# A Fourier mixing stage: half of the transform's columns, and channel and group weights merged on the chip

### What does this kernel compute?

```python
def fourier_mix(u, w_four):
    ug = u.reshape(B, N, N_FOURIER_GROUPS, FOURIER_GROUP_DIM).astype(jnp.float32)
    mixed = jnp.fft.fft2(ug, axes=(1, 3), norm='ortho').real.astype(u.dtype)
    return jnp.einsum('bngc,gcd->bngd', mixed, w_four).reshape(B, N, FOURIER_WIDTH)

attn = windowed_gqa_with_context(q, k, v, kc, vc, sink[i])
four = fourier_mix(u, w_fourier[i])
mix = jnp.concatenate([attn, four], axis=-1) @ w_out[i]
```

### Which lines change?

The token transform of real tokens has a cosine side that is even and a sine side that is odd in the output token, so only 129 cosine and 127 sine columns are multiplied (256 in place of 512). Channel matrix and group weights are multiplied with each other once for both layers, early in layer 0 (`merged_done`, `merged_ready`), into `cos_w` and `sin_w`; the two later steps of a call become one product of 129 columns and one of 127. ScalarE copies the transform's result and the sine products out of PSUM; VectorE adds and subtracts them with the cosine products in PSUM and writes the second half of the tokens in reverse order. `attention` begins on TensorE when the first two of the four j are written. The sine products use PSUM banks 6 and 7, so a later call also waits for the last outputs of the attention before it (`at_o`).

```diff
-    dft = np.concatenate([np.cos(turn), np.sin(turn)], 1).reshape(2, P, 2 * T).transpose(1, 0, 2).reshape(P, -1)
+    half = np.concatenate([np.cos(turn)[:, :EVEN], np.sin(turn)[:, 1:1 + ODD]], 1)
+    dft = half.reshape(2, P, T).transpose(1, 0, 2).reshape(P, -1)
...
             def fourier(call, l, which):            # ScalarE
                 for j in range(QT):
                     act.wait_ge(fo_dft, call * QT + j + 1)
-                    nc.scalar.copy(fu[:, j, :], ps[:, j, :]).then_inc(fo_fu, 1)
-                for j in range(QT):
-                    act.wait_ge(fo_ch, call * QT + j + 1)
-                    nc.scalar.copy(fm[:, j, :], ps[:, j, 0:T]).then_inc(fo_fm, 1)
-                for j in range(QT):
-                    act.wait_ge(fo_w, call * QT + j + 1)
-                    nc.scalar.copy(mixin[:, QT + j, token_cols(l, which)], ps[:, j, T:2 * T]).then_inc(fo_out, 1)
+                    nc.scalar.copy(fu[:, j, :], ps[:, j, 0:T]).then_inc(fo_fu, 1)
+                for n in range(2):
+                    js = slice(2 * n, 2 * n + 2)
+                    act.wait_ge(fo_sine, call * 2 + n + 1)
+                    nc.scalar.copy(odd[:, js, 0:ODD], ps[:, 6 + n, :].rearrange("p (a t) -> p a t", a=2)[:, :, 0:ODD])\
+                        .then_inc(fo_odd, 1)
...
+            def fourier(call, l, which):            # VectorE, ahead of its attention
+                at = token_cols(l, which).start
+                for n in range(2):
+                    js, to = slice(2 * n, 2 * n + 2), slice(QT + 2 * n, QT + 2 * n + 2)
+                    even = ps[:, js, 1:1 + ODD]
+                    dve.wait_ge(fo_odd, call * 2 + n + 1)
+                    dve.wait_ge(fo_cosine, call * 2 + n + 1)
+                    nc.vector.tensor_tensor(mixin[:, to, at + 1:at + 1 + ODD], even, odd[:, js, 0:ODD], ALU.add)
+                    nc.vector.tensor_tensor(mixin[:, to, at + T - 1:at + T // 2:-1], even, odd[:, js, 0:ODD],
+                                            ALU.subtract)
+                    ends = ps[:, js, 0:EVEN:T // 2]
+                    nc.vector.tensor_copy(mixin[:, to, at:at + EVEN:T // 2], ends).then_inc(fo_out, 1)
...
                         nc.vector.tensor_tensor(lo, ring_a[:, c % 2, t % 2], hi.bitcast(F32), ALU.subtract)\
                             .then_inc(a_used if t % 2 else first_even, 1)
+                        if t == 3:
+                            dve.wait_ge(merged_done, 1)
+                            for bank, merged in ((0, cos_w), (2, sin_w)):
+                                ins = nc.vector.tensor_copy(merged.rearrange("p (a b) c -> p a (b c)", a=2),
+                                                            ps[:, bank:bank + 2, :])
+                            ins.then_inc(merged_ready, 1)
...
             def fourier(call, l, which):            # TensorE
                 if call:
-                    pe.wait_ge(fo_out, call * QT)
+                    pe.wait_ge(fo_out, call * 2)
+                    pe.wait_ge(at_o, call * 8)
...
                 for j in range(QT):
                     for b in range(2):
-                        mm = nc.tensor.matmul(ps[:, j, :], u_tok[:, 2 * which + b, j * P:(j + 1) * P],
-                                              const1("dft")[:, b * 2 * T:(b + 1) * 2 * T], start=(b == 0), stop=(b == 1))
+                        mm = nc.tensor.matmul(ps[:, j, 0:T], u_tok[:, 2 * which + b, j * P:(j + 1) * P],
+                                              const1("dft")[:, b * T:(b + 1) * T], start=(b == 0), stop=(b == 1))
                     mm.then_inc(fo_dft, 1)
-                for j in range(QT):
-                    pe.wait_ge(fo_fu, call * QT + j + 1)
-                    nc.tensor.matmul(ps[:, j, 0:T], const1("chc"), fu[:, j, 0:T], start=True, stop=False)
-                    nc.tensor.matmul(ps[:, j, 0:T], const1("chs"), fu[:, j, T:2 * T], start=False, stop=True)\
-                        .then_inc(fo_ch, 1)
-                for j in range(QT):
-                    pe.wait_ge(fo_fm, call * QT + j + 1)
-                    nc.tensor.matmul(ps[:, j, T:2 * T], wfour[:, l * QT + j, :], fm[:, j, :], start=True, stop=True)\
-                        .then_inc(fo_w, 1)
+                for n in range(2):
+                    for j in (2 * n, 2 * n + 1):
+                        pe.wait_ge(fo_fu, call * QT + j + 1)
+                        mm = nc.tensor.matmul(ps[:, 6 + n, j % 2 * T:j % 2 * T + ODD], sin_w[:, l * QT + j, :], fu[:, j, EVEN:T],
+                                              start=True, stop=True)
+                    mm.then_inc(fo_sine, 1)
+                    for j in (2 * n, 2 * n + 1):
+                        mm = nc.tensor.matmul(ps[:, j, 0:EVEN], cos_w[:, l * QT + j, :], fu[:, j, 0:EVEN],
+                                              start=True, stop=True)
+                    mm.then_inc(fo_cosine, 1)

             def attention(call, l, which):          # TensorE
-                pe.wait_ge(fo_out, (call + 1) * QT)
+                pe.wait_ge(fo_out, 2 * call + 1)
...
                 scores(0)
+                pe.wait_ge(fo_out, 2 * call + 2)
...
                 if l == 0:
                     project(stage, 0, h2, slice(0, 2 * T), mixed=(0, 1))
                     project(stage, 1, h2, slice(0, n_q))
+                    pe.wait_ge(const_loaded, 48)
+                    for bank, side in ((0, "chc"), (2, "chs")):
+                        for n in range(2):
+                            mm = nc.tensor.matmul(ps[:, bank + n, :], const1(side), wfour[:, n * QT:(n + 1) * QT, :],
+                                                  start=True, stop=True)
+                    mm.then_inc(merged_done, 1)
                     for t in (2, 3, 4):
                         split_project(t)
```

More of the change, by code:

```diff
@@ L69 @@
 N_A = A_B2[1] + B2_LAYER
+EVEN, ODD = T // 2 + 1, T // 2 - 1
 WORK = 27000
@@ L83, in spans @@
     return out, at
-C1, C1_N = spans([("cos", T), ("sin", T), ("rot", P), ("dft", 2 * 2 * T), ("chc", P), ("chs", P),
+C1, C1_N = spans([("cos", T), ("sin", T), ("rot", P), ("dft", 2 * T), ("chc", P), ("chs", P),
                   ("win", 2 * P)])
@@ L272, in program @@
         tiny = place(2, 8)
-        fm = place(QT, T)
         top[0] = max(top[0], SPLIT)
         early = work[:, 0:ADA_EARLY * 2 * KD * P].rearrange("p (g a b c) -> p g a b c", a=2, b=KD, c=P)
-        fu = place(QT, 2 * T)
-        hn = work[:, top[0] - KD * T:top[0]].rearrange("p (a b) -> p a b", b=T)
+        fourier_at = top[0]
+        fu = place(QT, T)
+        odd = place(QT, P)
+        top[0] = fourier_at + KD * T
+        hn = work[:, fourier_at:top[0]].rearrange("p (a b) -> p a b", b=T)
         xc = place(KD, T)
@@ L285, in program @@
         wfour = place(LAYERS * QT, P)
+        cos_w, sin_w = wfour, place(LAYERS * QT, P)
         def const1(name):
@@ L356, in program @@
         rope_rot, rope_sin, rope_cos, rope_out = (sem(n) for n in ("rope_rot", "rope_sin", "rope_cos", "rope_out"))
-        fo_dft, fo_fu, fo_ch, fo_fm, fo_w, fo_out = (
-            sem(n) for n in ("fo_dft", "fo_fu", "fo_ch", "fo_fm", "fo_w", "fo_out"))
+        fo_dft, fo_fu, fo_sine, fo_odd, fo_cosine, fo_out = (
+            sem(n) for n in ("fo_dft", "fo_fu", "fo_sine", "fo_odd", "fo_cosine", "fo_out"))
+        merged_done, merged_ready = sem("merged_done"), sem("merged_ready")
         at_sc, at_win, at_mx, at_nm, at_exp, at_snk, at_den, at_rd, at_pn, at_tr, at_pt, at_pv, at_o = (
@@ L489, in lat_written @@
         def lat_written(l, k):
-            return (fo_out, (2 * l + 1) * QT) if k >= QT else (at_o, 16 * l + (5 + k if l else 8))
+            return (fo_out, 4 * l + (k - QT) // 2 + 1) if k >= QT else (at_o, 16 * l + (5 + k if l else 8))
         def batch_of(g):
@@ L671, in _ @@
             pool.wait_ge(norm_out, n_id[("post_ffn", 1, 0)] + 1)
-            pool.wait_ge(fo_out, 3 * QT)
+            pool.wait_ge(fo_out, 6)
             nc.gpsimd.memset(z[:, :, 0:1], 0.0).then_inc(z_zero, 1)
@@ L1692, in _ @@
                 for which in ([0, 1] if l == 0 else [0]):
+                    fourier(acall, l, which)
                     attention(acall, l, which)
@@ L2608, in turn_heads @@
                     pe.wait_ge(const_loaded, 48)
+                    pe.wait_ge(merged_ready, 1)
                     for j in range(5):
```

### What did one profiled run look like?

How to read it: one execution, slowest core, us unless ns; L and a number is a source line. 1 busy time by engine, 2 the same in 40 slices (tenths; PEclk the granted TensorE clock), 3 DMA queues, 4 the chain that set the end, 5 groups by cost and what they waited for, 6 DMA issues and landing times.

```text
span 2409.9 us, 47516 instructions
## 1 busy us (share of the span) xinstructions
PE 2313.2 (96%) x19232; PEld 2062.4 (86%) x19232; DVE 1495.0 (62%) x2371; ACT 1056.7 (44%) x1653; POOL 300.0 (12%) x242
## 2 busy tenths in 40 slices
PE   7989999999999899899999999999999999999998
PEld 4757899999867799799898889899899988989997
DVE  3255466656536766676667554766766667655765
ACT  3255553544336433433355524433433455435333
POOL 0000000100000000000015427000000035345000
PEclk9999999999999999999999999999999998999999
DMA  7365544454336554355342214654454341225442
GB/s 296 123 229 210 218 165 178 182 184 175 122 142 228 212 187 183 111 200 187 135 157 89 90 71 150 226 186 186 163 183 183 114 140 71 89 73 206 186 183 104
DMA packets 65657, 392.53 MB, mean 163 GB/s; under 512 B 7280, under 2 KB 7536, under 8 KB 28144
## 3 DMA queue, kind: packets, MB, share of 16 engines
q1 hardware_dynamic: 64224, 383.81, 43.2%
q10 hardware_dynamic: 1008, 5.17, 0.6%
q0 software_dynamic: 288, 1.57, 0.2%
HBM read 389.48 MB, written 1.05 MB: 162 GB/s over the span
## 4 chain that ended last, share of the span: by engine, by line
PE 83%; DVE 7%; issue 3%; ACT 2%; POOL 2%; DMA 1%; SPq 0%; DVEq 0%; POOLq 0%; ACTq 0%
PE ps L2315 19%; PE ps L2317 10%; PE ps L2263 8%; PE ps L2264 8%; PE ps L2265 8%; PE ps L2269 4%; PE ps L2274 4%; PE ps L2270 4%; PE ps L2400 3%; PE ps L2826 3%; POOL t_lo L687 2%; PE ps L2967 1%; PE ps L2415 1%; DMA work<-in_wa 1%; DVE work L1588 1%
## 5 line engine op out<-in xcount | busy, mean ns | idle before, releaser
L2315 PE MATMUL ps<-h_parts,w_hi 128*128 128x512 f32 x2000 | 712.0, 398 | 1.6 <-DVE w_lo L1479 1.6
L2317 PE MATMUL ps<-h_parts,w_lo 128*128 128x256 f32 x2000 | 561.7, 281 | 0.0
L2315 PEld LDWEIGHTS ps<-h_parts,w_hi 128*128 128x128 f32 x2000 | 376.0, 188 | 89.4 <-DVE w_lo L1479 2.4
L2317 PEld LDWEIGHTS ps<-h_parts,w_lo 128*128 128x128 f32 x2000 | 378.0, 189 | 0.0
L1479 DVE TENSOR_TENSOR w_lo<-ring_a,w_hi 128x1024 fp32r<-128x1024 f32 x308 | 363.0, 1219 | 13.2 <-ACT w_hi L781 13.0
L2263 PE MATMUL ps<-hid_hi,d_hi 128*128 128x256 f32 x1232 | 349.0, 283 | 0.0
L2264 PE MATMUL ps<-hid_lo,d_hi 128*128 128x256 f32 x1232 | 348.8, 283 | 0.0
L2265 PE MATMUL ps<-hid_hi,d_lo 128*128 128x256 f32 x1232 | 348.6, 283 | 0.0
L814 ACT ACTIVATE sg<-sg 128x256 f32<-128x256 f32 x130 | 54.4, 418 | 649.8 <-DVE sg L1534 649.8
L781 ACT CAST w_hi<-ring_a 128x1024 fp32r<-128x1024 f32 x308 | 305.7, 1041 | 9.3 <-DMA ring_a<-in_wa 9.3
L1534 DVE TENSOR_REDUCE sg<-ps 128x256 f32<-128x512 f32 x130 | 89.8, 691 | 300.6 <-PE ps L2317 300.6
(11 more groups left out here) (391 smaller groups left out, 3853.3 us busy)
## 6 DMA issues: line engine op xcount, KB each, us to landing
ring_a<-in_wa SPq DMA_DIRECT2D x260, 1024.0 KB, 4.8
ring_d<-in_wd SPq DMA_DIRECT2D x154, 512.0 KB, 5.2
spares<-in_wa SPq DMA_DIRECT2D x14, 1024.0 KB, 6.3
ring_d<-in_wa SPq DMA_DIRECT2D x8, 1024.0 KB, 6.7
work<-in_wa SPq DMA_DIRECT2D x6, 1024.0 KB, 20.0
work<-in_small POOLq DMA_DIRECT2D x2, 768.0 KB, 4.7
work<-in_c ACTq DMA_DIRECT2D x1, 1088.0 KB, 5.1
c<-in_c ACTq DMA_DIRECT2D x1, 1045.0 KB, 7.7
```

The lines of the kernel that those rows point to most:

```text
L2315: nc.tensor.matmul(out, w_hi[:, f % 2, part, k, :], h_parts[:, k], start=(k == 0), stop=False, skip_group_check=True)
L2317: mm = nc.tensor.matmul(out[:, 1, :], w_lo[:, f % 2, part, k, :], h_hi[:, k, :], start=False, stop=(k == KD - 1), skip_group_check=True)
```

### How long did it take before?

| | before |
|---|---|
| median of 3 runs | 2412.64 us (2412.21 to 2414.31) |
| span of the profiled execution | 2409.9 us |
| PE busy | 2313.2 us, 96% |
| DVE busy | 1495.0 us, 62% |
| ACT busy | 1056.7 us, 44% |
| chain that ended last | PE 83%, DVE 7%, issue 3%, ACT 2% |

### What was expected?

The prediction took the stage as one serial chain of TensorE and ScalarE up to attention's first scores, three times: 21.5 us saved less 4.0 us of costs makes 17.5 us, so 2395 us, between 2390 and 2402 us.

### Faster or slower?

Faster: a run takes 0.7% less time than it did.

| | before | after |
|---|---|---|
| median of 4 runs | 2412.70 us (2412.21 to 2414.31) | 2397.41 us (2392.61 to 2399.45) |
| ratio, 95% interval | | 0.993 (0.9918 to 0.9941) |
| span of the profiled execution | 2409.9 us | 2397.7 us |
| PE busy | 2313.2 us | 2304.0 us |
| DVE busy | 1495.0 us | 1505.2 us |

The kernel became 15.3 us faster; the interval of the ratio stands for 14.2 to 19.8 us. The forecast was 17.5 us and 2395 us, with a range of 2390 to 2402.

A forecast was written before the change was run, and what follows sets the result against it.

The forecast's parts named there:

- The stage's new length: From the first transform product to attention's first scores: some 5.6 us instead of 12.78, saving 7.2 us a call.
- half of the transform's 7.13 us: Token transform on TensorE: 16 records at 0.45 us become half as long, 3.5 us.
- two pairs of products: Sine and cosine products on TensorE: scores need only the first half of 1.9 us, about 0.95 us.
- VectorE's three operations: Add, mirrored subtraction and small copy ahead of the scores: about 0.4 + 0.4 + 0.15 us.
- The copies: ScalarE: fu's copy hidden, its last 0.37 us covered by products; the sine copy (0.37 us) runs beside the cosine products.
- VectorE's second half: Second half of the stage's result on VectorE: ends before the first scores do.
- The merged product: Layer 0, TensorE's dense run: 8 more records of 512 columns at 0.44 us, costing 3.5 us in all.
- VectorE's copies: Layer 0: VectorE's two copies of the merged product's result fall into an idle stretch of 6.02 us.
- The new wait: Second call's transform waits for the last attention output, at 158.26 us against a start at 157.85 us: 0.5 us.
- Slower weight loads: Attention and the projections behind it paced by weight loads, merged product pure cost: 2416 us; chance of slower 0.02.

### Why was the prediction right?

**The main cause.** The stage was one serial chain from the token transform to attention's first scores, and the change cut that chain from 12.78 to 5.6 us in each of its three calls: 3 x 7.18 = 21.5 us. The product that merges the weights gives 3.43 us of that back and a new wait 0.76 us, which leaves 17.3 us; the measured gain was 15.3 us, with an interval of 14.2 to 19.8 us.

**The stage's new length.** The prediction put it at some 5.6 us, from half of the transform's 7.13 us (3.5), two pairs of products with about 128 columns (0.95), and VectorE's three operations (0.95). These terms make 5.4 us; the other 0.2 us had no row. The trace shows 5.60, 5.57 and 5.59 us. In layer 1 they are 3.72 us for the transform, 0.90 for the products, 0.83 for VectorE and 0.13 of handovers, so the terms were right in kind and the rounding up happened to cover the rest. The copies were hidden as assumed. VectorE's second half was to be done before the first scores: in layer 1 it was, by 0.32 us, but in the second call, with narrower scores, it ended 0.14 us behind them, which cost 0.02 us.

**Which part carries it.** The halved columns with VectorE's adds and mirrors, alone, made a call 8.08 us long and the kernel 10.6 us faster. Merging the weights, alone, made a call 11.05 us long and the kernel 1.7 us faster, with an interval that doesn't exclude no change. With both, the call is another 2.49 us shorter than with the columns alone. Of that, 0.84 us is the early start: the scores begin when half of the result is written, 697.86 us in layer 1, where the other half was done at 698.70 us (argued from the trace, not tried by itself). The remaining 1.65 us is the group product's step. By this split the merge beside the columns is worth about 3 x 1.65 - 3.43 = 1.5 us net, and the rest comes from the columns and the early start. Merge and early start together make 3 x 2.49 - 3.43 = 4.0 us, and the medians with and without them differ by 4.2 us.

**The merged product.** The prediction charged it with 3.5 us of TensorE time, all on the path, and VectorE's copies with nothing. From the first projection to the first split product it took 13.57 us in a kernel without it and 17.00 us in one with it, at the same clock: 3.43 us. The copies did cost nothing: the first split product and the first Fourier call both start 4.53 us later than before.

**The new wait.** The second call's transform now waits for the last outputs of the attention before it. This was put at 0.5 us, from the old start of the transform to the end of the last output's copy (0.41 us in the rows). The trace shows 0.76 us: the 0.35 us from the copy's end to the transform's start come on top, a handover that the prediction left out. With the wait moved behind the transform, the transform started 1.03 us after the attention's last products instead of 1.79. Some wait is needed, since the sine products write PSUM banks 6 and 7, where attention's outputs stand until ScalarE has copied them. By the Trainium skill, "PSUM — Partial Sum Buffer" (section "PSUM bank collisions raise a hardware error"), two engines must also not touch one PSUM bank in the same partitions at the same time; no run here shows a collision.

**Slower weight loads.** The prediction saw one way to end slower: attention and the projections behind it paced by weight loads, which an earlier start doesn't speed up. Attention was not: at the first scores of layer 1 the two traces are 15.2 us apart (713.10 and 697.86 us), and some 15 us further on, at a later pair of heads, still 15.2 us (728.50 and 713.26 us). Nor were the projections: over the 530 us from the second call's first scores to the third call's transform 0.96 us were lost, at a stretch of half clock (below). By the end of the spans 12.2 us are left of it in this execution, the slowest of the four.

**What stays open.** The sum of 17.3 us lies 2 us above the measured median. In the traced execution of the kernel after it holds up to the third call. The first scores there come 15.2 us earlier than before, and 0.43 us of head start at the first projection, 21.5 us from the three calls, less 3.43 and 0.76 us and less two losses in work that the change doesn't touch make the same 15.2 us. The first loss is 1.54 us in the projections ahead of the merged product, where the granted clock was 0.66 from 35 to 40 us and 1.00 in the kernel before. The second is 0.96 us between the second call's first scores (161.61 us against 170.62) and the third call's transform (692.27 against 700.32); there 3.5 us of split products ran at half clock, first the kernel after, then the same work before (columns: window, length and TensorE's busy time in us with its records, granted clock, DMA's busy share, GB/s):

```profile
253.50:257.00 3.50, 3.50 (x19) 0.51 1.00 414
```

```profile
262.50:266.00 3.50, 3.50 (x31) 1.00 0.99 412
```

Behind the third call another 3 us go. Part of it lies in longer stretches of half clock (17 us at 0.50 from 1315 us on, against two of 7 us at 0.52 before), part where both clocks are full; this was not followed to its end. That the change causes such stretches was not shown. The one at 35 us stands in both traces of kernels that have the halved columns and the merged product, and in none of the four others. The one at 253 us stands at the same work with the merge alone and with the merged product left out, but not in the kernel before, not with the columns alone and not with the wait moved.

A run's mean clock doesn't tell its time for sure either: among 13 runs of the kernel before the two were almost unrelated, while the four runs of the kernel after are ordered by it. It also counts stretches that cost nothing. In the kernel after the clock was 0.50 and 0.52 in the two windows from 15 to 25 us, with TensorE waiting 3.31 us for weights in the first, and the same products were 0.32 us ahead of the kernel before at 14.22 us and 0.43 us ahead at 30.43 us.

### What carries over to other kernels?

Price a stage by its length from the first product to whatever waits for it, and split a change of several parts by that length: here the trace of each part alone gave its share to about 0.05 us, while the times of whole runs of one kernel spread over 3.8 to 6.8 us. Using a symmetry to halve the widest product (4.70 us a call) beat taking a step out (1.73 us), since VectorE's adds and mirrors were cheap (0.34 us from one to the next) and stood where a copy had been needed anyway. Work that is moved out of a repeated stage must be repeated often enough: with three calls, the merged product took 3.43 us and saved 5.2 us without the halved columns.

### What was not expected of the hardware?

TensorE's clock fell for a few microseconds in the kernel after at places that the change doesn't touch. The weight loads of the projections at the head of layer 0 show both levels:

```profile
37.05 0.34 PEld L2426 LDWEIGHTS ps<-work,ring_a 128*128 128x128 f32 x1 [0.52 <-issue]
37.90 0.34 PEld L2426 LDWEIGHTS ps<-work,ring_a 128*128 128x128 f32 x1 [0.52 <-ACT work L964]
...
39.04 0.19 PEld L2426 LDWEIGHTS ps<-work,ring_a 128*128 128x128 f32 x1 [0.24 <-issue]
39.47 0.19 PEld L2426 LDWEIGHTS ps<-work,ring_a 128*128 128x128 f32 x1 [0.24 <-issue]
```

They follow each other by 0.85 us and a moment later by 0.43 us, which is 1.2 and 2.4 GHz. The Trainium skill names these two levels in "TensorE: Matmul & The Clock Gate" (section "What's actually happening"), and the two distances agree. TensorE had idled 1.64 us ahead of the projections, but it did so in all six traces, and in four of them the clock was full there. The split products around 253 us are alike: TensorE had idled 2.12 us ahead of them in all six traces, and the clock fell right after that in three of them and stayed full in the three others.
